# Moving the modulation sums to the end of each delta-rule head, with a square and a load moved beside them

**Profile.** How to read it: one execution, slowest core, us unless ns; L and a number is a source line. 1 busy time by engine, 2 the same in 40 slices (tenths; PEclk the granted TensorE clock), 3 DMA queues, 4 the chain that set the end, 5 groups by cost and what they waited for, 6 DMA issues and landing times.

```text
span 2217.5 us, 29386 instructions
## 1 busy us (share of the span) xinstructions
PE 2149.7 (97%) x11960; PEld 1714.7 (77%) x11960; DVE 1156.2 (52%) x1595; ACT 603.4 (27%) x1234; POOL 1215.2 (55%) x687
## 2 busy tenths in 40 slices
PE   7899999989999999999999999999999999999998
PEld 5777777778888887777788888777777878887886
DVE  4666676567457374654431322477764365346332
ACT  4434544322112023342320201422332230002113
POOL 5433333368778676333566666554445276657663
PEclk9999999999999999999999999999999999999999
DMA  8523322246465453111333333322224133333331
GB/s 272 182 68 91 101 68 87 77 146 208 140 203 176 156 181 106 60 50 49 116 101 95 95 95 95 96 82 70 67 60 121 38 114 98 96 92 95 105 105 67
DMA packets 366019, 239.88 MB, mean 108 GB/s; under 512 B 11351, under 2 KB 350653, under 8 KB 365758
## 3 DMA queue, kind: packets, MB, share of 16 engines
q1 hardware_dynamic: 364268, 234.07, 35.1%
q10 hardware_dynamic: 1618, 3.94, 0.5%
HBM read 233.79 MB, written 4.19 MB: 107 GB/s over the span
## 4 chain that ended last, share of the span: by engine, by line
PE 88%; DVE 5%; POOL 2%; ACT 2%; DMA 1%; issue 1%; SPq 1%; ACTq 0%; DVEq 0%; POOLq 0%
PE bank L611 16%; PE bank L612 16%; PE bank L613 16%; PE bank L835 8%; PE bank L630 3%; PE bank L632 3%; PE bank L631 3%; PE mid L901 2%; POOL wL L570 1%; PE mid L1409 1%; PE bank L647 1%; PE bank L649 1%; PE bank L648 1%; PE bank L868 1%; DVE WIDE L2083 1%
## 5 line engine op out<-in xcount | busy, mean ns | idle before, releaser
L568 POOL TENSOR_SCALAR wH<-stage 128x1024 fp32r<-128x1024 f32 (+1 forms) x340 | 385.5, 1134 | 947.2 <-PE bank L613 258.7
L570 POOL TENSOR_TENSOR wL<-stage,wH 128x1024 fp32r<-128x1024 f32 (+1 forms) x340 | 830.5, 2443 | 28.4
L611 PE MATMUL bank<-hH,wH 128*128 128x512 f32 x944 | 368.5, 390 | 0.7 <-DVE A L2160 0.3
L613 PE MATMUL bank<-hH,wL 128*128 128x512 f32 x944 | 367.4, 389 | 0.0
L612 PE MATMUL bank<-hL,wH 128*128 128x512 f32 x944 | 367.3, 389 | 0.0
L611 PE MATMUL bank<-RA,wH 128*128 128x512 f32 (+1 forms) x788 | 284.8, 361 | 6.8 <-DVE RA L2174 3.0
L612 PE MATMUL bank<-RA,wH 128*128 128x512 f32 (+1 forms) x788 | 282.5, 359 | 0.0
L613 PE MATMUL bank<-RA,wL 128*128 128x512 f32 (+1 forms) x788 | 282.5, 359 | 0.0
L611 PEld LDWEIGHTS bank<-hH,wH 128*128 128x128 f32 x944 | 177.2, 188 | 39.8 <-issue 3.3
L613 PEld LDWEIGHTS bank<-hH,wL 128*128 128x128 f32 x944 | 177.2, 188 | 36.9
L612 PEld LDWEIGHTS bank<-hL,wH 128*128 128x128 f32 x944 | 177.2, 188 | 36.6 <-issue 0.2
(11 more groups left out here) (418 smaller groups left out, 3520.2 us busy)
## 6 DMA issues: line engine op xcount, KB each, us to landing
WIDE<-in_ada_t SPq DMA_DIRECT2D x46, 1024.0 KB, 6.1
stage<-in_ffn_w_gate SPq DMA_DIRECT2D x44, 512.0 KB, 3.8
stage<-in_ffn_w_up SPq DMA_DIRECT2D x44, 512.0 KB, 3.9
stage<-in_c_wkv SPq DMA_DIRECT2D x32, 512.0 KB, 3.9
stage<-in_gdn_w_in SPq DMA_DIRECT2D x32, 512.0 KB, 4.0
stage<-in_ffn_w_down SPq DMA_DIRECT2D x32, 512.0 KB, 3.9
stage<-in_o_w_in SPq DMA_DIRECT2D x32, 512.0 KB, 4.0
stage<-in_e_w_in SPq DMA_DIRECT2D x26, 512.0 KB, 3.8
```

The lines of the kernel that those rows point to most:

```text
L568: pool.tensor_scalar(high[:, 0:n], raw[:, 0:n], 1.0, 0.0, ALU.mult, ALU.add).then_inc(w_high, 1)
L570: pool.tensor_tensor(low[:, 0:n], raw[:, 0:n], high[:, 0:n].bitcast(F32), ALU.subtract).then_inc(w_split, 1)
L611: pe.matmul(bank[:, 0:n], h[:, k, c], xh[:, k, :], start=first and k == 0, stop=False)
L613: mm = pe.matmul(bank[:, 0:n], l[:, k, c], xh[:, k, :], start=False, stop=last and k == kc - 1)
```

**Old kernel.**

| | before |
|---|---|
| time, median of 3 | 2220.28 us (2219.45 to 2222.07) |
| profiled execution | 2219.45 us, span 2217.5 us |
| busy: PE / PEld / DVE | 2149.7 / 1714.7 / 1156.2 us |
| busy: ACT / POOL | 603.4 / 1215.2 us |
| chain that ended last | PE 88%, DVE 5%, POOL 2%, ACT 2% |
| span 184 to 227 us (one head) | PE 42.26 of 43.00 us busy, clock 1.00 |

**Computes.**

```python
mod = c_act @ ada_w[layer] + ada_b[layer]          # 6 x 1024 per layer: shifts, scales, gates
h = rmsnorm(x, norm_mix_g[layer]) * (1.0 + scale_m) + shift_m
x = x + gate_m * gdn_mixer(h, ...)                 # 8 heads of 128, chunks of 64

def chunk_gated_delta_rule(q, k, v, g, beta):      # per head
    L = jnp.where(strict, (kb @ k.T) * decay, 0.0)
    A = L + eye                                    # unit lower triangular, solved below
    u = triangular_solve(A, v * beta)
    w = triangular_solve(A, kb * exp(g_cum))
    attn = (q @ k.T) * decay
    def step(S, xs):                               # over chunks
        v_new = u_i - w_i @ S
        o_i = q_i @ S + attn_i @ v_new
        S = S * gl_i + k_i.T @ v_new
# then o = rmsnorm(o) * silu(gate), and o @ w_out
```

**Change tried.** Four edits, all in the delta-rule layer. VectorE sums the three `ada_w` rows of a head in one block behind everything else of that head, in place of one row behind each state update. VectorE's sum of squares of the head's output (`head_sums`) comes ahead of the key factors of the next head. ScalarE squares the head's output ahead of the table load and the three small functions of the next head, in place of behind them. The last `ada_w` load of the layer is issued ahead of all `gdn_out` slabs, in place of behind the second.

```diff
@@ sync engine @@
-            vout = by_cols(a["gdn_w_out"][0])
-            for k in range(KD):
-                load(SLAB0["gdn_out"] + k, vout[k], KD)
-                if k == 1:
-                    head_ada(7)
+            head_ada(7)
+            residual_loads("gdn_out", a["gdn_w_out"][0], KD)
@@ ScalarE @@
             def head_open(i):
+                if i:
+                    head_squares(i - 1)
                 act.preload_act_table_set(LN_EXP)
...
                 act.activation(k_norm, k_log, ACT.Exp, scale=0.5).then_inc(g["rk"], 1)
-                if i:
-                    head_squares(i - 1)
@@ VectorE @@
-            def ada_row(r):
-                ada_sum(ADA_HEAD + r // 2, (r % 2,))
+            def ada_rows(i):
+                for r in range(3 * i, 3 * i + 3):
+                    ada_sum(ADA_HEAD + r // 2, (r % 2,))
...
                     ins.then_inc(g["s"], 1)
                     if ahead:
                         conv(i + 1, 2, (2 - t,))
-                    ada_row(3 * i + t)
                 if ahead:
                     decay_rows(i + 1)
                     keys_by_beta(i + 1)
+                head_sums(i)
+                if ahead:
                     key_factors(i + 1)
-                head_sums(i)
+                ada_rows(i)
```

**After the run.** New time over old: 1.0166, so slower.

| | before | after |
|---|---|---|
| time, median of 4 | 2221.01 us (2219.45 to 2222.07) | 2257.85 us (2256.09 to 2258.67) |
| profiled execution, span | 2217.5 us | 2254.8 us |

The kernel became slower: ratio 1.0166, 95% interval 1.0148 to 1.0183, 36.8 us of the medians and 37.3 us of the spans: 1.7%, which is small, but the slowest run before and the fastest after lie 34 us apart. The forecast was slower, 2233 us with a range up to 2248; the way was right, the size was nearly three times too small (+13 against +37), and the measured time lies above the range.

A forecast was written before the change was run, and what follows sets the result against it. TensorE is nearly always busy in the heads, so only its waits move the end. The sum was -4.7 + 13.5 + 2 = +10.8, with part of the second meeting about +13: 2233 us, from 2221 to 2248.

The forecast's parts named there:

- The wait that goes away: In seven heads, TensorE's 0.7 us wait for the second state update, behind a modulation row, disappears: 4.7 us gained.
- The rows against the gap: Between heads, three rows plus one GpSimd meeting take 5.9 us, 3.0 more than VectorE's 2.88 us idle gap.
- The second meeting with GpSimd: After the rows, late masks may run into GpSimd's next subtraction: up to 2 us more per head, only partly counted.
- 1.06 us of slack: Between heads, the inverse's starting matrix was ready at 230.92 and TensorE took it at 231.98.
- 1.9, in seven heads: TensorE's predicted wait in each head because the rows overrun the gap, beyond the slack: 13.5 us in all.
- The last head: Rows ahead of the gated output, and first output slabs behind the moved modulation load, lose 1 to 3 us.
- The strongest way to the other side: Between heads, rows interleave with GpSimd's pass and fit the gap; only 4.7 us remain, 2215.6 us; faster had chance 0.12.

**Why the forecast had the way right and the size too small.**

**The main cause.** The three modulation rows in one block at the end of a head delay VectorE's next masks so that the last four of them, small products that begin the triangular inverse, run into GpSimd's work on its next weight slab. TensorE waits 4.35 us for the inverse's starting matrix in each of six heads and then runs at half its clock for a while. With only the rows put back behind the state updates, the kernel took 2218.6 us against 2257.9, and 2220.2 for the kernel before: without the block nothing of the loss is left. Of the 37.3 us, 26.1 are these waits, some 9.2 (by difference) the clock behind them, and some 6.7 (by difference) what the last head and the work behind it add, less the 4.7 us of an earlier wait that is gone.

**The wait that goes away: right.** The forecast took 0.7 us per head, 4.7 in all, from the wait for the second state update. That wait is absent in the changed kernel.

**The rows against the gap: nearly right.** The forecast set 5.9 us of rows (one meeting with GpSimd included) against the 2.88 us that VectorE sat idle between two heads. They took 6.0 us, and the first mask came 2.6 us later relative to the keys before it (8.10 against 5.51 us), where 3.0 was forecast.

**The second meeting with GpSimd: the step that failed first, a term that was mis-sized.** The forecast named the case that the late masks run into GpSimd's next slab, "up to 2 us more per head", but put only about 2 us for the whole kernel into the sum. It came in full in each of six heads. In five of them the four masks took 4.08 us in place of 1.24, 2.84 us more, because the delayed masks arrive just as GpSimd starts its next slab; in the other one the masks took 1.96 us and the operation behind them 2.53 in place of 0.42, which is as much in all. About 0.7 us of it is GpSimd's first pass over the slab and the rest its subtraction. With this term the wait works out: 2.6 + 2.84 - 1.06 us of slack = 4.38, and 4.35 was measured; the forecast had 1.9, in seven heads. The seventh, the last head, waited for output weights instead. With GpSimd's subtraction cut to a sixteenth the masks took 1.24 us and no wait was left (2213.3 us). The Trainium skill, on the page "SBUF — State Buffer", section "SBUF: two separate sides", says that a VectorE operation with two inputs in SBUF and a GpSimd operation that reads SBUF take the port pair they share as an exclusive lock, held by the first for its whole instruction. The trace of the changed kernel agrees: the first row of a block (3.46 us) ends 1.1 us behind GpSimd's subtraction of 2.38 us, while a VectorE subtraction with one operand in PSUM, begun at 451.24 during a GpSimd subtraction that ran from 450.10 to 452.46, took its usual 0.42 us.

**The clock: missing from the sum.** Behind each of the six long waits TensorE's granted clock was 0.50 to 0.54 over the next 3.3 to 3.5 us, which cost 1.54 us at the one followed matmul by matmul and by difference some 9.2 us in all. It was uneven: behind the fifth wait the clock was 0.50 from 340.9 to 344.4 us and still 0.57 to 347.8, and that head lost 6.2 us. The forecast counted only the wait. With one of the three rows moved out of the block, to behind the third state update, the waits were at most 1.1 us, and the clock stayed at 1.00 behind all of them. The Trainium skill, on the page "TensorE: Matmul & The Clock Gate", section "What's actually happening", says that a gate in front of the array is set by how busy TensorE has been lately and has two states, 1.2 and 2.4 GHz. The trace agrees: the clock fell behind idle stretches of 4.35 us, and 0.50 and 1.00 are these two levels.

**The last head: too small, and for a reason that the load alone doesn't give.** The forecast put 1 to 3 us on the last head. The last head lost more: ScalarE's square of its output came 6.7 us later than the six heads explain, and its exit lost another 1.0 us, as the rows stand ahead of the gated output. The first head's square comes 2.7 us earlier, but that is mostly the square's own new place: with the rows put back it comes 2.1 us earlier too. So the last head itself lost some 7.3 us up to that square. The trace shows 6.0 us of waiting for output weights behind the moved load, but with the load put back the kernel still took 2256.1 us: TensorE then waited 5.2 us for the masks instead, which stood behind two GpSimd subtractions and the pass between them. The late rows hold the head up either way.

**The strongest way to the other side.** That VectorE's rows fit into the gap after all and only the gain of 4.7 us is left, 2215.6 us, did not happen with three rows. With two it does: with one row moved behind the third state update and the modulation load put back, the kernel took 2216.8 us.

**What to carry to other kernels.**

Work that nothing waits for still has a place to be put: find the stretch where the engine is idle by more than the work's length as measured beside its neighbours there, and follow the next work on that engine to what it will meet when it is late. A delay of 2.6 us was worth 5.9 us per head here (4.35 of wait and 1.54 of clock, the mean over six heads), because it carried later work into another engine's pass and left TensorE idle for 4 us, behind which its clock was halved. So price a delay on the busiest engine in steps, not in proportion, and look for the amount of moved work that stays below the step.

**What the runs showed of the hardware that was not expected.**

TensorE's granted clock fell from 0.99 to 0.50 (1.2 GHz) behind a single wait of 4.35 us, ahead of which TensorE had been busy for 42.73 of 42.80 us (150.0 to 192.8); it was 0.50 from 197.2 to 200.6 us, and 1.00 again behind that. And VectorE's operations of 0.28 us were stretched one by one by what GpSimd was running: in the opening at 192.6 us the four masks took 0.28, 0.28, 1.01 and 2.41 us. It goes both ways: in the last head of the changed kernel, where GpSimd's passes met VectorE's rows one behind another, a first pass took 2.03 us and a subtraction 3.24, against 1.05 and about 2.4 elsewhere.
